# Norm weight applied before the transposes, the first weight tile's units by token halves, and its low part on another engine

### What is the reference?

```python
def rms_norm(x, g):
    xf = x.astype(jnp.float32)
    y = xf * lax.rsqrt(jnp.mean(xf * xf, axis=-1, keepdims=True) + EPS)
    return (y * g.astype(jnp.float32)).astype(x.dtype)

def trunk_layer(x, p, s0, k_past, v_past, lam_init):
    h = rms_norm(x, p['norm_mix'])
    z = h @ p['w_in']          # 1024 x 8208
    qa, ka, va, ra, da, qb, kb, vb, ga, gb = jnp.split(z, offsets, axis=-1)
    ...
```

### What does the change do?

The norm weight is loaded as a row for all partitions (`g_row`) and multiplied onto the rows together with the reciprocal root, in one VectorE operation per tile ahead of the transposes. ScalarE then writes `h_hi` from PSUM, and VectorE writes `h_lo` in one subtraction. ScalarE applies a square root once at the start, as soon as `eps` is there. The four units of the first weight tile go by token halves (both feature blocks of the first half, then of the second); the first half needs three token tiles, and TensorE turns the fifth tile between the first and the second unit. The low part of the first weight tile goes from GpSimd to VectorE. SyncE starts the weight loads after the second token tile has landed instead of the third.

```diff
--- before.py
+++ after.py
@@ -75,6 +75,8 @@
         parts = [(i, 0) for i in range(0, NTILE, 2)] if token_major else [(f, h) for f in range(tiles[n][2] // P) for h in range(2)]
         if kind in ("va", "ra", "vb"):
             parts = parts[-1:] + parts[:-1]
+        if n == 0:
+            parts = sorted(parts, key=lambda part: part[1])
         for m, (a, b) in enumerate(parts):
             if kind in ("va", "ra", "vb") and a == NTILE - 1:
                 eng = "D"
@@ -156,6 +158,7 @@
         fmA = at("fmA", AT_FM, [P, 8, NT])
         x0 = at("x0", AT_KB, [P, NTILE, D])
         sq0 = at("sq0", AT_KB + 20480, [P, D])
+        g_row = at("g_row", 193952, [P, D])
         h_s = lamt[:].rearrange("p a b -> p (a b)").rearrange("p (c t) -> p c t", t=TS)
         va = at("va", AT_KB, [P, NTILE, GH * DV])
         ra = at("ra", AT_KB + 20480, [P, NTILE, GH * DV])
@@ -276,7 +279,7 @@
         s_dve = sem("s_dve")
         s_act = sem("s_act")
         s_lamp, s_lame = sem("s_lamp"), sem("s_lame")
-        s_xsq, s_xrs = sem("s_xsq"), sem("s_xrs")
+        s_xsq, s_xhigh = sem("s_xsq"), sem("s_xhigh")
         s_h = sem("s_h")
         s_hx = sem("s_hx")
         s_hT = sem("s_hT")
@@ -474,9 +477,8 @@
                     sp.dma_start(br[:, 0:NG], b_router_group.broadcast_to([P, NG])).then_inc(s_wcode, 16)
                     sp.dma_start(br[:, NG:NG + NE], b_router_expert.broadcast_to([P, NE])).then_inc(s_wcode, 16)
 
-            with nc.allow_non_contiguous_dma("a few parameter columns"):
-                sp.dma_start(g_mix, norm_mix[0].rearrange("(c p) -> p c", p=P)).then_inc(s_gmix, 16)
-            sp.wait_ge(s_x[2], 16)
+            sp.dma_start(g_row[:], norm_mix.broadcast_to([P, D])).then_inc(s_gmix, 16)
+            sp.wait_ge(s_x[1], 16)
             for n, (name, col, width) in enumerate(wtiles):
                 if n == RING:
                     small_loads()
@@ -541,13 +543,13 @@
                 ins.then_inc(s_pool, 1)
                 pool.wait_ge(s_pool, steps[0])
 
+            step(pool.memset(eps[:], EPS))
             step(pool.memset(ident[:], 0.0))
             step(pool.affine_select(out=ident[:], in_=ident[:], compare_op=ALU.not_equal, fill=1.0, base=0,
                                     pattern=[[-1, P]], channel_multiplier=1))
             step(pool.memset(ones[:], 1.0))
             step(pool.memset(wc_hi[:].bitcast(F32), 0.0))
             step(pool.memset(wc_lo[:].bitcast(F32), 0.0))
-            step(pool.memset(eps[:], EPS))
             step(pool.memset(trif[:], 1.0))
             step(pool.affine_select(out=trif[:], in_=trif[:], compare_op=ALU.is_ge, fill=0.0, base=0,
                                     pattern=[[1, P]], channel_multiplier=-1))
@@ -555,7 +557,8 @@
             step(pool.memset(keep[:], 1.0))
             step(pool.memset(keep[:, 0:TP].rearrange("p (c t) -> p c t", t=P)[:, :, 0:1], 0.0))
             pool.memset(keep[:, TP:TP + 1], 0.0).then_inc(s_const, 1)
-            for n in range(2):
+            for n in range(1, 2):
+                pool.wait_ge(s_lo, n)
                 pool.wait_ge(s_hi, n + 1)
                 pool.tensor_tensor(piece(w_lo, n), piece(ring, n), piece(w_hi, n).bitcast(F32), ALU.subtract).then_inc(s_lo, 1)
                 pool.wait_ge(s_lo, n + 1)
@@ -708,7 +711,8 @@
             for i, (t0, n) in enumerate(TILES):
                 src = x_prompt[0, t0:t0 + n] if i < NTILE - 1 else x_sample[0]
                 act.dma_start(x0[0:n, i], src).then_inc(s_x[i], 16)
-            act.wait_ge(s_const, 1)
+            act.wait_ge(s_pool, 1)
+            act.activation(stat[:, 63:64], eps[:], ACT.Sqrt)
 
             def take_apart(n):
 
@@ -717,21 +721,30 @@
                     act.wait_ge(s_unit, stage_units[n - RING][-1] + 1)
                 act.activation(piece(w_hi, n), piece(ring, n), ACT.Copy).then_inc(s_hi, 1)
 
-            def scale_x(i):
+            def x_squares(i):
 
                 n = TILES[i][1]
-                act.wait_ge(s_xrs, i + 1)
-                act.activation(x0[0:n, i], x0[0:n, i], ACT.Copy, scale=stat[0:n, 8 + i:9 + i]).then_inc(s_h, 1)
-
-            for i, (t0, n) in enumerate(TILES):
                 act.wait_ge(s_x[i], 16)
                 step(act.activation(sq0[0:n], x0[0:n, i], ACT.Square, accum_out=stat[0:n, i:i + 1]))
                 act.activation(stat[0:n, 8 + i:9 + i], stat[0:n, i:i + 1], ACT.Sqrt, bias=eps[0:n], scale=1.0 / D).then_inc(s_xsq, 1)
-                if i:
-                    scale_x(i - 1)
-                if i == 3:
-                    take_apart(0)
-            scale_x(NTILE - 1)
+
+            def x_high(i):
+
+                t0, n = TILES[i]
+                b = 4 + 2 * (i % 2)
+                act.wait_ge(s_hx, i + 1)
+                act.activation(h_hi[:, :, t0:t0 + n], ps[:, b:b + 2].rearrange("p b (c t) -> p (b c) t", t=P)[:, :, 0:n], ACT.Copy).then_inc(s_xhigh, 1)
+
+            for i in range(3):
+                x_squares(i)
+            x_high(0)
+            x_squares(3)
+            x_high(1)
+            x_high(2)
+            take_apart(0)
+            x_squares(4)
+            x_high(3)
+            x_high(4)
 
             def do(what, i=0):
                 if what == "code":
@@ -1017,14 +1030,19 @@
                     last = pe.transpose(out, src, ident[0:ident_n, 0:ident_n])
                 last.then_inc(done, 1)
 
-            pe.wait_ge(s_const, 1)
-            for i, (t0, n) in enumerate(TILES):
+            def x_turn(i):
+
+                n = TILES[i][1]
                 pe.wait_ge(s_h, i + 1)
                 if i >= 2:
                     pe.wait_ge(s_hT, i - 1)
                 b = 4 + 2 * (i % 2)
                 transposes(n, [(ps[:, b + c // 4, P * (c % 4):P * (c % 4) + n], x0[0:n, i, P * c:P * c + P]) for c in range(KC)], s_hx)
-            pe.wait_ge(s_hT, NTILE)
+
+            pe.wait_ge(s_const, 1)
+            for i in range(NTILE - 1):
+                x_turn(i)
+            pe.wait_ge(s_hT, 3)
 
             def three_products(out, left, right, first, final):
 
@@ -1228,6 +1246,10 @@
                     for what in hooks.get(u, []):
                         do(*what)
                     continue
+                if u == 1:
+                    x_turn(NTILE - 1)
+                if u == 2:
+                    pe.wait_ge(s_hT, NTILE)
                 if d["first"]:
                     pe.wait_ge(s_lo, n + 1)
                     if kind == "wo" and d["nth"] == 0:
@@ -1374,25 +1396,34 @@
                 dve.wait_ge(s_dve, steps[0])
 
             dve.memset(att[:], 0.0).then_inc(s_mz, 1)
-            def over_x_root(i):
+            def x_rows_scaled(i):
+
                 n = TILES[i][1]
                 dve.wait_ge(s_xsq, i + 1)
-                dve.reciprocal(stat[0:n, 8 + i:9 + i], stat[0:n, 8 + i:9 + i]).then_inc(s_xrs, 1)
-
-            over_x_root(0)
-            over_x_root(1)
-            dve.wait_ge(s_gmix, 16)
-            for i, (t0, n) in enumerate(TILES):
-                if i + 2 < NTILE:
-                    over_x_root(i + 2)
-                dve.wait_ge(s_hx, i + 1)
+                step(dve.reciprocal(stat[0:n, 8 + i:9 + i], stat[0:n, 8 + i:9 + i]))
+                if i == 0:
+                    dve.wait_ge(s_gmix, 16)
+                dve.scalar_tensor_tensor(x0[0:n, i], x0[0:n, i], stat[0:n, 8 + i:9 + i], g_row[0:n], ALU.mult, ALU.mult).then_inc(s_h, 1)
+
+            def x_low(i):
+
+                t0, n = TILES[i]
                 b = 4 + 2 * (i % 2)
-                src = ps[:, b:b + 2].rearrange("p b (c t) -> p (b c) t", t=P)[:, :, 0:n]
-                step(dve.tensor_tensor(h_hi[:, :, t0:t0 + n], src, rep(g_mix, 2, n), ALU.mult))
-                for c in range(KC):
-                    last = dve.scalar_tensor_tensor(h_lo[:, c, t0:t0 + n], src[:, c], g_mix[:, c:c + 1],
-                                                    h_hi[:, c, t0:t0 + n].bitcast(F32), ALU.mult, ALU.subtract)
-                last.then_inc(s_hT, 1)
+                dve.wait_ge(s_xhigh, i + 1)
+                dve.tensor_tensor(h_lo[:, :, t0:t0 + n], ps[:, b:b + 2].rearrange("p b (c t) -> p (b c) t", t=P)[:, :, 0:n],
+                                  h_hi[:, :, t0:t0 + n].bitcast(F32), ALU.subtract).then_inc(s_hT, 1)
+
+            for i in range(3):
+                x_rows_scaled(i)
+            x_low(0)
+            x_rows_scaled(3)
+            x_low(1)
+            x_low(2)
+            dve.wait_ge(s_hi, 1)
+            dve.tensor_tensor(piece(w_lo, 0), piece(ring, 0), piece(w_hi, 0).bitcast(F32), ALU.subtract).then_inc(s_lo, 1)
+            x_rows_scaled(4)
+            x_low(3)
+            x_low(4)
 
             def take_apart(n):
 
```

### What did one profiled run look like?

How to read it: one execution, slowest core, us unless ns; L and a number is a source line. 1 busy time by engine, 2 the same in 40 slices (tenths; PEclk the granted TensorE clock), 3 DMA queues, 4 the chain that set the end, 5 groups by cost and what they waited for, 6 DMA issues and landing times.

```text
span 1120.4 us, 17355 instructions
## 1 busy us (share of the span) xinstructions
PE 1004.7 (90%) x7078; PEld 907.0 (81%) x7078; DVE 661.2 (59%) x964; ACT 538.2 (48%) x710; POOL 141.6 (13%) x138
## 2 busy tenths in 40 slices
PE   3999999999999999999898999962899999999940
PEld 2998899998999888888887999962688888888830
DVE  5334842453233476777654663266598988989827
ACT  6225633422222354454746331151578788887722
POOL 3300000000000133332310100041001010110003
PEclk9999999999999999999999999975899999999975
DMA  7844555435455385654542637033599999999726
GB/s 160 260 48 76 67 85 70 102 52 98 76 72 136 97 89 75 51 79 96 171 138 69 193 115 299 1 118 129 172 356 412 414 413 414 414 414 413 271 116 238
DMA packets 125514, 198.01 MB, mean 177 GB/s; under 512 B 10864, under 2 KB 72304, under 8 KB 125440
## 3 DMA queue, kind: packets, MB, share of 16 engines
q1 hardware_dynamic: 112336, 149.37, 49.7%
q0 software_dynamic: 10176, 36.97, 8.9%
q10 hardware_dynamic: 2928, 10.62, 2.4%
HBM read 174.40 MB, written 22.54 MB: 176 GB/s over the span
## 4 chain that ended last, share of the span: by engine, by line
PE 78%; DVE 9%; ACT 5%; DMA 5%; issue 3%; POOL 0%; ACTq 0%; DVEq 0%; POOLq 0%; SPq 0%
PE ps L1032 22%; PE ps L1034 22%; PE ps L1033 22%; PE ps L1017 5%; DMA ring<-in_w_in_dram 3%; PE ps L1166 2%; PE ps L1152 2%; ACT w_hi L718 1%; DVE x L1796 1%; DVE h_lo L1393 1%; PE ps L1128 1%; PE ps L1096 1%; DVE e_lo L1733 1%; PE ps L1246 1%; DVE w_lo L1404 1%
## 5 line engine op out<-in xcount | busy, mean ns | idle before, releaser
L1733 DVE TENSOR_TENSOR e_lo<-raw,e_hi 128x2048 fp32r<-128x2048 f32 x94 | 215.0, 2288 | 46.7 <-ACT e_hi L919 46.3
L919 ACT ACTIVATE e_hi<-raw 128x2048 fp32r<-128x2048 f32 x96 | 184.1, 1918 | 68.5 <-PE ps L1034 52.5
L1032 PE MATMUL ps<-h_hi,w_hi 128*128 128x272 f32 x640 | 190.0, 297 | 3.9 <-DVE h_lo L1393 3.9
L1034 PE MATMUL ps<-h_hi,w_lo 128*128 128x272 f32 x640 | 185.6, 290 | 0.0
L1033 PE MATMUL ps<-h_lo,w_hi 128*128 128x272 f32 x640 | 185.2, 289 | 0.0
L718 ACT ACTIVATE w_hi<-ring 128x1024 fp32r<-128x1024 f32 (+1 forms) x60 | 87.2, 1454 | 116.2 <-PE ps L1034 107.0
L1404 DVE TENSOR_TENSOR w_lo<-ring,w_hi 128x2048 fp32r<-128x2048 f32 (+1 forms) x44 | 81.7, 1856 | 103.0 <-ACT w_hi L718 103.0
L1032 PEld LDWEIGHTS ps<-h_hi,w_hi 128*128 128x128 f32 x640 | 121.7, 190 | 5.1 <-DVE h_lo L1393 4.1
L1033 PEld LDWEIGHTS ps<-h_lo,w_hi 128*128 128x128 f32 x640 | 121.8, 190 | 0.2
L1034 PEld LDWEIGHTS ps<-h_hi,w_lo 128*128 128x128 f32 x640 | 121.3, 190 | 0.0
L1032 PE MATMUL ps<-w_hi,h_hi 128*128 128x256 f32 x384 | 110.1, 287 | 2.5 <-DVE va L1611 2.5
(11 more groups left out here) (362 smaller groups left out, 2043.4 us busy)
## 6 DMA issues: line engine op xcount, KB each, us to landing
raw<-in_w_gate_dram SPq DMA_DIRECT2D x32, 1024.0 KB, 9.7
raw<-in_w_up_dram SPq DMA_DIRECT2D x32, 1024.0 KB, 10.1
raw<-in_w_down_dram SPq DMA_DIRECT2D x32, 1024.0 KB, 8.8
ring<-in_w_in_dram SPq DMA_DIRECT2D x24, 1024.0 KB, 9.5
ring<-in_w_in_dram SPq DMA_DIRECT2D x16, 512.0 KB, 8.5
y_rows<-yo ACTq DMA_DIRECT2D x16, 512.0 KB, 6.0
y_rows<-att POOLq DMA_DIRECT2D x8, 512.0 KB, 13.9
kraw<-in_cache_k_dram POOLq DMA_DIRECT2D x8, 512.0 KB, 6.0
```

Of the source, the lines that this page charges most:

```text
L919: act.activation(e_hi[:, buf], raw[:, slot], ACT.Copy).then_inc(s_ehi, 1)
L1032: pe.matmul(out, left[0], right[0], start=first, stop=False)
L1034: return pe.matmul(out, left[1], right[0], start=False, stop=final)
L1733: dve.tensor_tensor(e_lo[:, buf], raw[:, slot], e_hi[:, buf].bitcast(F32), ALU.subtract).then_inc(s_elo, 1)
```

### What were the times without the change?

| | |
|---|---|
| time, median of 3 | 1125.38 us (1123.23 to 1125.75) |
| profiled execution | 1122.5 us, span 1120.4 us |
| mean granted TensorE clock | 0.954 |
| PE busy | 1004.7 us, 90% |
| DVE busy | 661.2 us, 59% |
| ACT busy | 538.2 us, 48% |
| POOL busy | 141.6 us, 13% |
| chain that ended last | PE 78%, DVE 9%, ACT 5%, DMA 5% |

### Faster or slower?

About level: a run takes 0.31% less time than it did.

| | before | after |
|---|---|---|
| time, median of 8 runs | 1124.54 us (1123.23 to 1125.75) | 1121.06 us (1118.29 to 1122.43) |
| ratio | | 0.9969, 95% interval 0.9959 to 0.9979 |
| profiled execution, span | 1122.5 us, 1120.4 us | 1120.96 us, 1119.0 us |
| mean granted TensorE clock | 0.954 | 0.947 |
| PE / DVE / ACT / POOL busy | 1004.7 / 661.2 / 538.2 / 141.6 us | 1006.5 / 661.9 / 535.6 / 136.8 us |

What follows compares the result with a forecast made beforehand. Entry bound by a chain to the first projection matmul (28.73 us), then by unit 0's bank, held by parameter loads; unit 3 at 36.1 instead of 40.4 us gains 4.3 us: 1121.1 us, range 1117.8 to 1124.1.

Steps and rivals of the forecast that it cites:

- The entry's own terms: First projection matmul: starts near 16.67 + 1.91 + 2.29 = 20.9 us, 7.8 us earlier than 28.73.
- this is not the gain: Start of projection: the 7.8 us saved reach the end only as far as TensorE's later units can follow.
- The bound by unit 0's bank: Unit 3 waits until ScalarE empties unit 0 after the parameter loads: starts at 36.1 instead of 40.4 us, 4.3 gained.
- The step that failed: the clock: TensorE idle 2.5 us ahead of unit 3; low clock there, costing 2.6 us, was only a risk outside the 1121.1 us.
- The sum: Whole kernel: 4.3 us gained at unit 3's start, at most half a microsecond more, giving 1121.1 us.
- the way to no gain: Idle stretch ahead of unit 3: clock falls, 2.6 us paid twice, 1.7 us left; with a late weight tile nothing.
- the forecast's own alternative: Clock falls in the idle stretch ahead of unit 3: 1.7 us gain left, 1123.7 us.
- What was left of the rest: Weight tiles behind the entry: tile 1's low part and the third weight tile should still arrive in time; no size given.

### Why the forecast time came true although two steps were wrong

**What made the kernel faster.** The main cause is the shorter entry, most of which is lost again. It starts the projection 8.3 us earlier (20.46 us instead of 28.73). TensorE does the projection in units, one PSUM bank each, with three banks in turn; the fourth one (unit 3, counted from 0) needs the bank of unit 0, which ScalarE empties only after all small parameter loads, at about 35.5 us in the old and the new kernel. So the fourth unit's start moved by 4.5 us, from 40.4 to 35.86, and a low clock behind the wait took about 2.6 of them back. Of this the later work keeps 0.7 to 2.0 us in two traces of either entry. With the banks emptied ahead of the parameter work the changed kernel took 1115.1 us instead of 1121.1 (0.9918 of the old kernel's time instead of 0.9969), and the same move on the old kernel gave a ratio of 0.9996: the parameter loads are the limit, and only once the entry is short.

**The entry's own terms.** The forecast was a first matmul near 20.9 us, from the landing of the weights, a high part of 1.91 us and a low part of 2.29 us. Measured were 20.46 us and the same two durations. Right, and so was the claim that this is not the gain.

**The bound by unit 0's bank.** Forecast: unit 3 starts at 36.1 us, 4.3 us gained. Measured: 35.86 us, 4.5 us gained. Two runs show that the entry behind it hardly counts: with the first low part back on GpSimd the projection began 3.1 us later and unit 3 only 0.4 us later; with the second unit made to wait 0.9 us for the last tokens, later work moved by 0.2 us.

**The step that failed: the clock.** The sum let unit 3 run at full clock behind the gap and named its fall only as the way to no gain. The fall is what happened: TensorE idled 3.76 us (not 2.5, as the first three units ended at 32.1 us, not 33.6), the granted clock was 0.50 (the lower level, 1.2 GHz) from 35.8 to 41 us, and 23 matmuls ran where 39 to 43 fit at full clock. With the gap filled by matmuls that nobody reads, unit 3 ran at full clock and later work began 2.0 us earlier. The wait for unit 0's bank lowered the clock in all four traces in which it was long (3.44 to 4.4 us), and in neither of the two in which it was 0.3 us. The Trainium skill, "TensorE: Matmul & The Clock Gate", Part 1, states that an idle array drops to 1.2 GHz and that only activity brings 2.4 GHz back; the traces agree, with 0.50 behind the gap and 1.00 later. With the fall, the forecast's own alternative was a gain of 1.7 us and 1123.7 us; the traces give the entry 0.7 to 2.0 us.

**The step that was missing: the tail.** The measured gain is 3.5 us, 1.8 more than those 1.7. In the traces the tail, over 1000 us behind the entry, is 1.4 us shorter: ScalarE steps over eight unused blocks, and the last step took 1.50 us before the change and 0.11 after it. By the traces the changed kernel executes one instruction less on ScalarE (1077 instead of 1078: a table load and a separate wait less, a square root more), so the later instructions stand one place earlier. With one tiny ScalarE instruction added at the start of the changed kernel the step took 1.69 us again. The Trainium skill, "Runtime: NRT & Kernel Launch", Instruction fetch mechanics, states that a taken branch to code that is not in the engine's instruction memory waits for a transfer of that code. A stall behind one of eight like steps that comes and goes with a shift by one instruction agrees with this, but no run here shows for what ScalarE waited: between 1086 and 1087 us one transfer of instructions of 0.02 MB stands in the trace with the stall and in the one without. That run's timed ratio (0.9968, 0.9955 to 0.9982) is no different from the change's own, so how much of the 3.5 us belongs to the tail stays open: entry and tail together make 2.1 to 3.4 us in the traces, but with the stall back the kernel was still timed at 3.3 us under the kernel before, by the interval 2.0 to 5.1. That the forecast of 1121.1 us met the measured 1121.06 is therefore luck in part. It left the loss to the clock, 2.0 to 2.6 us, out of its sum, and it had no term for what came on top of the entry; these two errors have opposite signs. It also counted 4.3 us down from 1125.38 us, the median of three runs of the kernel before, where the median of eight is 1124.54: the forecast gain was 4.3 us and the measured one 3.5.

**What was left of the rest.** Tile 1's low part and the third weight tile arrived in time, as forecast: TensorE shows no wait for a weight tile between unit 3 and 60 us.

### What carries over to other kernels?

When a prologue is shortened, look for the first thing behind it that is held by something else, here a bank whose emptying stands behind unrelated loads in an engine's program order; move that too, or the gain turns into a gap. Price such a gap at its length plus the low clock behind it, about 2 us here: a slower start that left only 0.3 us of waiting lost nothing in the timings. And when a measured gain is larger than the traces show where the change acts, compare the tails: a change of one instruction can move a stall far away.

### What was not expected of the hardware?

- A gap of 2.6 us on TensorE (between 543 and 547.4 us) was enough to lower the granted clock, to 0.50 in the changed kernel's trace; it did so in eight of nine traces and left the clock at 1.00 in the one of the kernel before. The gaps of 3.44 to 4.4 us ahead of unit 3 lowered it in all four traces that had them.
- At the entry of the kernel before the granted clock reads 1.00 from 28.7 to 34 us, while 23 matmuls took those 5.3 us and full pace is 0.126 us for one: the column can miss a low stretch, and the spacing of the matmuls shows it.
- ScalarE's step over a skipped block took 0.1 us, but 1.43 to 1.69 us for the last of eight in the three traces in which its code stood one instruction later.
